# Constant loads, gate rows, token-major copies and affine steps put beside other work in a three-layer mixer and expert kernel

### What is the reference?

```python
mod = silu(c) @ w_ada + b_ada            # six sections of 1024: shifts, scales, gates
sh1, sc1, g1, sh2, sc2, g2 = split(mod, 6)
h = rms_norm(x, norm_mix_g) * (1 + sc1) + sh1
y = mixer(h)                             # layer 0: HGRN2 scan and differential attention
x = x + g1 * y
h = rms_norm(x, norm_ffn_g) * (1 + sc2) + sh2
aff = sigmoid(h @ router_w)              # route to 2 of 16 experts (layer 2: 2 of 32)
for each expert e: hid = silu(xb @ w_gate[e]) * (xb @ w_up[e]); yb = hid @ w_down[e]
x = x + g2 * (weighted sum of the two experts' outputs)
```

### What does the change do?

It moves four kinds of work. The constant loads are issued beside the first projection, behind the feed of four more chunks, and the opening and the turn behind it feed two chunks each. The gate rows of the first mixer are laid out beside the norm of the HGRN2 heads, with the diagonals and the copies on ScalarE. The token-major copies run beside the routing, on TensorE and ScalarE, instead of ahead of the logits. Bias and factors of the modulations are settled beside the HGRN2 rounds and beside the first experts instead of in a phase of their own.

```diff
 def project(...):                       # first projection, beside=other_constants(K)
         def _(sp):
+            if beside:
+                beside["sync"](sp)
             K.feed(sp, n_chunks)
 def other_constants(K):
+    def sync(sp):
+        K.feed(sp, 4)
+        for dst, src in K.rest:
+            sp.dma_start(dst, src).then_inc(K.rest_loaded, 16)
 def opening(K):
-            K.feed(sp, M.n)
-            for dst, src in K.rest:
-                sp.dma_start(dst, src).then_inc(K.rest_loaded, 16)
+            K.feed(sp, 2)
 def turn(..., feed=0):                  # feed=2 after the opening
+        @block.sync
+        def _(sp):
+            K.feed(sp, feed)
+def spread_beside(K, section, streams, scratch, banks):
+    def tensor(pe):
+        for s in streams:
+            for k in range(KT):
+                n = s * KT + k
+                pe.wait_ge(diag.sem, diag.at(n + 1))
+                ins = pe.matmul(K.PS[:, banks[2 * s + k // 4], (k % 4) * P:(k % 4) * P + P], K.ONES[:, :],
+                                scratch[:, n * P:n * P + P], start=True, stop=True, skip_group_check=True)
+                if k % 4 == 3:
+                    ins.then_inc(done.sem, done.up())
+    def scalar(act):
+        for s in streams:
+            for k in range(KT):
+                n = s * KT + k
+                act.activation(scratch[:, n * P:n * P + P], K.IDENT[:, :], ACT.Copy,
+                               scale=K.MOD[:, 8 * section + k, s:s + 1]).then_inc(diag.sem, diag.up())
+        for b in range(2 * len(streams)):
+            act.wait_ge(done.sem, done.at(b + 1))
+            act.activation(K.GB[:, b // 2, (b % 2) * 512:(b % 2) * 512 + 512], K.PS[:, banks[b], :], ACT.Copy)
 def normalise(..., beside=None):
         def _(act):
+            if beside:
+                beside["scalar"](act)       # ahead of the root
 def hgrn2(K, HT, YT):
             v.memset(K.HA[:, :, :], 0.0).then_inc(own.sem, own.up())
             v.wait_ge(own.sem, own.last())
+            settle_modulation(K, v, 0, "ada_b0", ("mix0", "ffn0"), (2, 6))
...
-    normalise(K, (0, 1, 2, 3), P, heads, heads, groups=4)
+    normalise(K, (0, 1, 2, 3), P, heads, heads, groups=4,
+              beside=spread_beside(K, 2, (0, 1), K.AREA[:, 20:24, :], (0, 1, 2, 3)))
 def experts(...):                       # before: in the phase of the logits, copies on VectorE
+    def turn_back(pe):
+        for j in range(2 * NT):
+            if j >= 4:
+                pe.wait_ge(taken.sem, taken.at(j - 3))
+            for k in range(4):
+                t = tiles[j // 2]
+                ins = pe.transpose(K.PS[:, 4 + j % 4, k * P:k * P + P],
+                                   HT[:, 4 * (j % 2) + k, t * P:t * P + P], K.IDENT[:, :])
+            ins.then_inc(filled.sem, filled.up())
+    def write_rows(act):
+        for j in range(2 * NT):
+            act.wait_ge(filled.sem, filled.at(j + 1))
+            act.activation(H2[:, j // 2, (j % 2) * 512:(j % 2) * 512 + 512], K.PS[:, 4 + j % 4, :], ACT.Copy
+                           ).then_inc(taken.sem, taken.up())
+            if j % 2:
+                act.wait_ge(taken.sem, taken.at(j + 1))
+                i = j // 2
+                act.dma_start(K.ROWS_IN[i * P:i * P + P, :], H2[:, i, :]).then_inc(K.rows_written, 16)
-    route(K, NT)
+    route(K, NT, turn_back, write_rows)  # write_rows follows the sigmoid
 quad_experts, paired_experts:
                 places_of_tokens(K, v, own, NT, E, C)
+                K.beside_experts(v)         # settle_modulation of the next layer
 stages:
-            modulation(K, 0, "ada_b0", ("mix0", "ffn0"), (2, 6))
-            gated_residual(K, all_tiles, YT, 2)
+            gated_residual(K, all_tiles, YT, 2, spread_before=True)
-            modulation(K, 1, "ada_b1", ("mix1", "ffn1"))
+            K.MOD = K.MODS[1]
-            modulation(K, 2, "ada_b2", ("norm1", "norm2"))
+            K.MOD = K.MODS[2]
```

More of the change, by code:

```diff
@@ L327, in vector @@
         v.wait_ge(own.sem, own.last())
-    return {"at": 3, "tensor": tensor, "vector": vector, "scalar": scalar}
+    return {"at": 3, "sync": sync, "tensor": tensor, "vector": vector, "scalar": scalar}
 class Modulation:
@@ L438, in _, with settle_modulation, modulation @@
                 M.place(v, u)
-def modulation(K, layer, bias, gains, sections=(0, 6)):
-    K.MOD, n = K.MODS[layer], (2, 2, 1)[layer]
+def settle_modulation(K, v, layer, bias, gains, sections=(0, 6)):
+    MOD, n = K.MODS[layer], (2, 2, 1)[layer]
     own = K.counted("vector_step")
     a, b = 8 * sections[0], 8 * sections[1]
+    offset = K.col(bias, b - a, a).rearrange("p (f o) -> p f o", o=1).to_broadcast([P, b - a, n])
+    v.tensor_tensor(MOD[:, a:b, :], MOD[:, a:b, :], offset, ALU.add).then_inc(own.sem, own.up())
+    v.wait_ge(own.sem, own.last())
+    for i, (sec, gain) in enumerate(((1, gains[0]), (4, gains[1]))):
+        if not sections[0] <= sec < sections[1]:
+            continue
+        for s in range(n):
+            ins = v.tensor_scalar(K.AFF[:, i, :, s], MOD[:, 8 * sec:8 * sec + 8, s], 1.0, None, ALU.add)
+            ins.then_inc(own.sem, own.up())
+            v.wait_ge(own.sem, own.last())
+            ins = v.tensor_tensor(K.AFF[:, i, :, s], K.AFF[:, i, :, s], K.col(gain, KT), ALU.mult)
+            ins.then_inc(own.sem, own.up())
+            v.wait_ge(own.sem, own.last())
+def modulation(K, layer, bias, gains, sections=(0, 6)):
+    K.MOD = K.MODS[layer]
     with K.phase("affine") as block:
@@ L448, in _, with normalise @@
         def _(v):
[L449 to L464, removed]
+            settle_modulation(K, v, layer, bias, gains, sections)
+def normalise(K, tiles, width, source, scaled, groups=1, beside=None):
     own, sums, root = K.counted("vector_step"), K.counted("square_sums"), K.counted("roots")
@@ L496, in _ @@
                     v.tensor_tensor(scaled(t), source(t), r.to_broadcast([P, groups, width]), ALU.mult)
+        if beside:
+            block.tensor(beside["tensor"])
         @block.scalar
         def _(act):
+            if beside:
+                beside["scalar"](act)
             if groups == 1:
@@ L513, in _, with turn @@
                     act.activation(scaled(t), source(t), ACT.Copy, scale=K.STAT[:, i:i + 1])
-def turn(K, tiles, n, source, drain, banks=8):
+def turn(K, tiles, n, source, drain, banks=8, feed=0):
     filled = K.counted("bank_filled")
@@ L578, in drain @@
         return ins
-    turn(K, tiles, KT, lambda t, k: K.YN[:, t, k * P:k * P + P], drain)
+    turn(K, tiles, KT, lambda t, k: K.YN[:, t, k * P:k * P + P], drain, feed=2 if normed else 0)
 def spread(K, source, out):
@@ L605, in _, with gated_residual @@
                     ins.then_inc(own.sem, own.up())
-def gated_residual(K, tiles, YT, section):
+def spread_beside(K, section, streams, scratch, banks):
+    diag, done = K.counted("gate_diagonals"), K.counted("gate_rows")
+    scratch = scratch.rearrange("p a n -> p (a n)")
+    def tensor(pe):
[16 more added lines that the diff above has]
+            act.activation(K.GB[:, b // 2, (b % 2) * 512:(b % 2) * 512 + 512], K.PS[:, banks[b], :], ACT.Copy)
+    return {"tensor": tensor, "scalar": scalar}
+def gated_residual(K, tiles, YT, section, spread_before=False):
     streams = (0, 1) if len(tiles) == 4 else (0,)
-    for s in streams:
+    for s in () if spread_before else streams:
         spread(K, lambda k, s=s: K.MOD[:, 8 * section + k, s:s + 1], K.GB[:, s, :])
@@ L1556, in ranks_below, with route_first @@
     v.wait_ge(own.sem, own.last())
-def route_first(K, NT):
+def route_first(K, NT, turn_back, write_rows):
     own, exps = K.counted("vector_step"), K.counted("exponentials_ready")
@@ L1571, in _ @@
             ins.then_inc(exps.sem, exps.up())
+            write_rows(act)
+        @block.tensor
+        def _(pe):
+            turn_back(pe)
         @block.vector
@@ L1601, in _, with route_second @@
             v.tensor_tensor(aff, aff, total.to_broadcast([P, NT, 16]), ALU.mult)
-def route_second(K, NT):
+def route_second(K, NT, turn_back, write_rows):
     own, less, exps = K.counted("vector_step"), K.counted("logits_ready"), K.counted("exponentials_ready")
@@ L1613, in _ @@
                 act.activation(K.RT[:, 0:36], K.RT[:, 0:36], ACT.Exp).then_inc(exps.sem, exps.up())
+                if t == 0:
+                    write_rows(act)
+        @block.tensor
+        def _(pe):
+            turn_back(pe)
         @block.vector
@@ L2232, in _ @@
             places_of_tokens(K, v, own, NT, E, C)
+            K.beside_experts(v)
             for q in range(Q):
@@ L2288, in experts @@
     filled, taken, cleared = (K.counted(n) for n in ("bank_filled", "outputs_taken", "sums_cleared"))
-    with K.phase("token-major copy; router logits") as block:
+    with K.phase("router logits") as block:
         @block.tensor
         def _(pe):
[L2292 to L2300, removed]
             for i, t in enumerate(tiles):
@@ L2306, in _ @@
         def _(v):
```

(11 more changed lines are left out.)

### Where does the old version spend its time?

The page is one execution under the profiler, slowest core; times in us unless marked ns, Lnnn a source line. Parts: engine busy times, 40 slices in busy tenths (PEclk is TensorE's granted clock), DMA queues, the critical chain, the costliest instruction groups (busy, mean ns, idle before and its releaser), DMA issues. The chain is left out here.

```text
span 2636.5 us, 31771 instructions
## 1 busy us (share of the span) xinstructions
PE 2026.7 (77%) x12959; PEld 1112.6 (42%) x12959; DVE 697.2 (26%) x1856; ACT 407.2 (15%) x751; POOL 81.8 (3%) x87
## 2 busy tenths in 40 slices
PE   2976997768699999999379967777777464658785
PEld 1854474547433333333365732322222343535553
DVE  0155026862201010101425430000000335441112
ACT  1123113521100000000205210000000213111110
POOL 0000000000000000000100000000000000001111
PEclk7988998989699999999788979999999686769998
DMA  8210239951399999999420139999999320229996
GB/s 287 64 33 17 80 134 385 357 210 64 135 379 366 392 381 397 381 402 389 170 87 1 49 151 421 420 421 420 420 419 409 114 80 1 80 103 412 399 405 260
DMA packets 178348, 665.44 MB, mean 252 GB/s; under 512 B 19948, under 2 KB 63761, under 8 KB 141332
## 3 DMA queue, kind: packets, MB, share of 16 engines
q1 hardware_dynamic: 163128, 625.49, 61.1%
q0 software_dynamic: 10944, 23.09, 2.4%
q10 hardware_dynamic: 4124, 14.72, 1.4%
HBM read 653.78 MB, written 26.23 MB: 258 GB/s over the span
## 5 line engine op out<-in xcount | busy, mean ns | idle before, releaser
L2080 PE MATMUL PS<-ring,AREA 128*64 128x512 f32 x1792 | 414.6, 604 | 127.4 <-DMA ring<-moe_w_down_in 40.2
L1821 PE MATMUL PS<-ring,AREA 128*32 128x512 f32 x4608 | 511.3, 599 | 0.7 <-DMA ring<-moe_w_up_in 0.7
L132 PE MATMUL PS<-ring,AREA 128*128 128x256 f32 (+2 forms) x1496 | 334.0, 386 | 10.0 <-PEq L88 10.0
L132 PEld LDWEIGHTS PS<-ring,AREA 128*128 128x128 f32 x1496 | 286.8, 193 | 55.9 <-issue 17.3
L2080 PEld LDWEIGHTS PS<-ring,AREA 128*64 128x64 f32 x1792 | 142.4, 138 | 362.9 <-issue 345.0
L1821 PEld LDWEIGHTS PS<-ring,AREA 128*32 128x32 f32 x4608 | 145.2, 111 | 329.3 <-issue 323.4
L530 PE MATMUL PS<-IDENT,AREA 128*128 128x128 f32 (+1 forms) x286 | 60.0, 400 | 187.7 <-PEq L88 187.7
L2093 PE MATMUL PS<-ring,AREA 128*64 128x256 f32 x1024 | 119.9, 388 | 22.7 <-DMA ring<-w_gate_in 14.0
L530 PEld LDWEIGHTS PS<-IDENT,AREA 128*128 128x128 f32 (+1 forms) x286 | 54.8, 214 | 193.0 <-issue 192.5
L132 PE MATMUL PS<-AREA 128*64 128x128 f32 (+5 forms) x616 | 126.2, 366 | 5.9 <-ACT AREA L768 3.1
L132 PE MATMUL PS<-AREA,ring 128*128 128x512 f32 (+1 forms) x336 | 118.5, 516 | 14.6 <-PEq L88 14.6
(11 more groups left out here) (336 smaller groups left out, 1632.5 us busy)
## 6 DMA issues: line engine op xcount, KB each, us to landing
ring<-moe_w_gate_in SPq DMA_DIRECT2D x128, 1024.0 KB, 8.6
ring<-moe_w_up_in SPq DMA_DIRECT2D x128, 1024.0 KB, 9.9
ring<-moe_w_down_in SPq DMA_DIRECT2D x128, 1024.0 KB, 8.7
ring<-ada_w_in SPq DMA_DIRECT2D x48, 1024.0 KB, 10.4
ring<-w_gate_in SPq DMA_DIRECT2D x32, 1024.0 KB, 9.8
ring<-w_up_in SPq DMA_DIRECT2D x32, 1024.0 KB, 10.3
ring<-w_down_in SPq DMA_DIRECT2D x32, 1024.0 KB, 10.2
ring<-w_ada_in SPq DMA_DIRECT2D x24, 1024.0 KB, 8.4
```

Source lines behind the costliest of these rows:

```text
L132: ins = pe.matmul(out, left, right, start=first and i == 0, stop=last and i == len(pairs) - 1, skip_group_check=True)
L1821: ins = pe.matmul(K.PS[32 * j:32 * j + 32, bank, :], left[:, k, b * P + 32 * j:b * P + 32 * j + 32], w[i // 2][:, i % 2, half * 512:half * ...
L2080: ins = pe.matmul(K.PS[i * C:i * C + C, first_bank + half, :], left[:, (2 * c + k) * P + i * C:(2 * c + k) * P + i * C + C], pair[i][:, k, ...
```

### What were the times without the change?

| | value |
|---|---|
| time, median of 3 runs | 2632.14 us (2626.57 to 2635.97) |
| profiled execution | 2638.27 us, span 2636.5 us |
| PE, PEld, DVE, ACT busy | 77%, 42%, 26%, 15% of the span |
| HBM | 258 GB/s over the span |
| 36 to 62 us | PE, DVE and ACT busy 0.00 us, DMA share 0.85 |
| granted clock of PE, 0 to 36 and 71 to 120 us | 0.94 and 1.00 |
| one projection chunk, 71 to 113 us | 41.68 us for three chunks |
| ScalarE, 128x256 and 128x512 copies from PSUM | 0.38 us and 0.49 us |

### Did it help?

The kernel now needs 1.6% less time.

The changed kernel took 2589.83 us (median of 4 runs, 2584.7 to 2593.2) against 2629.79 us for the kernel before on the same chip. The ratio is 0.9838 with a 95% interval of 0.9811 to 0.9866, which is 42.6 us (1 - 0.9838 times 2629.79), 35 to 50 us by the interval. The two medians alone are 40.0 us apart. The forecast was 2591 us.

A forecast was written before the change was run, and what follows sets the result against it. Stages between barriers last as long as their slowest engine, so idle stretches between them bound the kernel. Savings of 25 + 8.5 + 6.5 + 3 - 1 = 42 us gave 2591 us, range 2582 to 2602.

The forecast's parts named there:

- opening: Kernel's start: constant loads moved beside the first projection let it begin near 45.5 instead of 71.4 us; 25 us net.
- end of the HGRN2 mixer, gate rows and affine: From affine and two spreads to the output projection: some 11 us leave the path, 8.5 net of a later root.
- token-major copies, three expert layers: Ahead of the router's logits: 32 transposes of 3.9 us leave the first layer's path, half as many later; 6.5 together.
- two further affine stages: Two more affine stages, beyond the one ending the HGRN2 mixer, were to bring 3 us.
- settling in the HGRN2 rounds: Settling inside the HGRN2 rounds was to cost 1 us, as VectorE leads there.
- The loads would hide beside the projection: First projection: six chunks of about 13.8 us hide the constant loads; first user after three chunks, some 41 us.
- The 1 us set aside for weights asked for late: Opening: first projection weights, requested only when the turn begins, may give back 1 of about 26 us.
- later root: HGRN2 norm: ScalarE's diagonals, copies and table load exceed its 4.75 us idle, so the root comes some 2.5 us later.
- first 3.5 us: Output projection ending the HGRN2 mixer: its first product comes about 3.5 us ahead of the drain at 593.05.
- ScalarE's eight drains: Expert layers: ScalarE's eight drains were to just about fit beside the routing, within the copies' 6.5 us.
- The strongest way to a slower kernel: First projection, 83 us at granted clock 1.00, might run at 0.50 without the idle stretch, ending near 2673 us.

### Why was the prediction right, and where a term was missed?

The measured ratio stands for 42.6 us, the forecast for 42. The parts, as the two profiled executions give them:

| part | forecast | by the traces |
|---|---|---|
| opening | 25 | 26.5 |
| end of the HGRN2 mixer, gate rows and affine | 8.5 | 7.0 |
| token-major copies, three expert layers | 6.5 | 4.0 |
| two further affine stages | 3 | 6.4 |
| settling in the HGRN2 rounds | -1 | -1.1 |
| sum | 42 | 42.8 |

The norm of HGRN2 began 27.0 us earlier, where the opening and the settling make 25.4. The other 1.6 came in stages with unchanged work between them and is in no row. The settling is read from VectorE, whose first step of the HGRN2 rounds came 2.02 us after the start of the memset ahead of it, instead of 0.94. That the sum came so near was partly luck: the affine stages gave 3.4 us more than forecast and the opening 1.5 more, the copies 2.5 less and the gate rows 1.5 less, and the measured interval runs from 35 to 50 us.

**The main cause** is the opening, and the forecast's reason held. Before the change SyncE went on issuing until 61.7 us while the last result of the stage stood at 35.8, and the barrier made every engine wait. With the opening's part alone put into the kernel before, the kernel took 2606.68 us, 0.9894 of before (interval 0.9871 to 0.9918, about 28 of the 42.6 us), and the first projection started at 45.18 us instead of 71.42. With only the constant loads moved and all eight chunks still fed in the opening it started at 50.40 us: 21.0 us were the loads, 5.5 us the weights issued ahead.

**The loads would hide beside the projection.** They did: issued until 72.0 us, needed at 83.5. The 1 us set aside for weights asked for late was not needed, since the projection started 1.46 us behind its barrier as before.

**The gate rows beside the norm.** The forecast was 11 us off the path and 2.5 us back for the later root. Both terms nearly held: from the start of the turn to the first product of the output projection it is 4.73 us instead of 15.87, so 11.1 left the path, and the root cost 2.0. The missed step is that the projection behind was to keep its first 3.5 us. The spreads had kept TensorE busy ahead of it. Without them TensorE sat idle 8.75 us, then had 3.6 us of turn, and the projection began at a granted clock of 0.50 of 2.4 GHz, which is 1.2 GHz. Its first drain came 5.86 us after its start instead of 3.73, so 2.1 us went back. With the spreads put back, and all else as changed, it was 3.73 again; with idle TensorE filled by unread products it was 3.73 too, and that kernel took 2583.67 us, 0.9815 of before (0.9799 to 0.9831). The Trainium skill, TensorE: Matmul & The Clock Gate, Part 1: The HAM clock gate, says that "the default state is throttled, and activity releases the throttle"; this trace agrees, with 0.50 in the projection's first 3.4 us and 1.00 from 560 us on.

**The token-major copies.** The forecast took off the length of the transposes, 3.9 us and twice about half of it, and let the rest stand. In the first layer the routing came 3.7 us nearer, with the logits 1.4 us longer and the turn ahead of them, whose work is unchanged, 1.5 us shorter. That is one execution: with the spreads put back the same stretch gained only 0.7. In the later layers 16 transposes were 3.4 us of path each, not half of 3.9, yet only 0.4 and 0.6 us came, because the transposes had brought the clock up for the logits behind them: 16 products took 3.95 us before and 6.98 us after, at a clock of 0.91 and 0.50. With the copies put back ahead of the logits they took 3.93 us; with the unread products in the norm ahead, 4.91 us. ScalarE's eight drains nearly fitted: the stage behind the first routing began 0.7 us later for them, which leaves 3.0 of the 3.7. The kernel with the copies put back took 2595.63 us, 0.9852 of before (0.9831 to 0.9874), which is not clear of the changed kernel.

**The affine stages.** They were worth 6.4 us instead of 3. The phases themselves with their barriers gave 2.5 us ahead of the second layer's mixer and 1.6 ahead of the third's. The other 2.3 came behind the third layer's, where the forecast had nothing: TensorE idled 8.16 us there instead of 10.07, and the projection's first drain came 3.73 us after its start instead of 6.07. It is 3.73 us in all four kernels without that phase and without added products in the norm there, and 5.9 to 6.1 in all three with the phase. No run puts this phase back alone, so the cause, less idle and with it the higher clock, is argued from the traces and not isolated.

**The strongest way to a slower kernel** was a lower clock in the long first projection, for want of the idle stretch ahead of it. It did not come: 83.6 us at a granted 1.00 before and after. The clock did cost time, but where less work stood ahead of a product group; where less rest did, in the third layer's mixer, it gave time.

The profiled executions differ by 51.4 us, 8.6 more than the rows of the table. The 1.6 us ahead of the HGRN2 norm are part of that, and about 7 lie in the first expert layer, whose largest group of products, 4608 records, spans 544.0 us in one and 537.3 us in the other with the same instructions. In the six other kernels it spans 538 to 542 us, with and without the parts of the change, so the change isn't shown to be the cause, and the comparison rests on the medians.

### What carries over to other kernels?

Between barriers, look at the issuing queues too: an engine that only issues transfers (26 us here, no engine busy) holds everybody, and both the small loads and the weights fed ahead belong to the next long stage of products. When work leaves TensorE ahead of a product group, price the group behind it at the lower clock: 16 products of 3.95 us in all took 6.98, which ate nearly all that the removed transposes gave. Look for the reverse too: where a phase without work for TensorE goes, the group behind may start at the higher clock. ScalarE's room beside a norm ends where its root is due, the root's table load included.

### What did the runs show of the hardware that was not expected?

- Unread products are cheap help if they fit: 22 and 9 of them in idle stretches nearly halved the time of the 16 transposes behind (3.65 to 1.94 us). Too many are dear: 40 take about 9.1 us at full clock, and that kernel stood at 0.9979 of before, the well-sized one at 0.9815.
- ScalarE's copies needed no table of their own: no table was loaded between 377.12 us, ahead of exponentials, and 541.07, and the sixteen scaled copies at 534.35 ran in between. The table for the root was loaded only ahead of it, 1.28 us, begun 0.01 us behind the last copy and with the root 0.01 us behind its end. The Trainium skill, ScalarE: Activation LUTs, What ACT_TABLE_LOAD costs, gives 1283 ns for the load, which agrees, and about 1380 ns of drain on top, of which this trace shows nothing.
- The same work can hit either clock level after nearly the same idle time. After 8.75 us idle and 3.6 us of turn the output projection of the first mixer began at 0.50; after 8.16 us idle and 3.65 us of turn the third mixer's projection ran at 1.00. A gain that hangs on this should be looked up in several kernels' traces.
